# Memory keys and values at the head of the kernel, modulation in eight blocks, value rows behind the second norm

**Trace summary.** The page is one execution under the profiler, slowest core; times in us unless marked ns, Lnnn a source line. Parts: engine busy times, 40 slices in busy tenths (PEclk is TensorE's granted clock), DMA queues, the critical chain, the costliest instruction groups (busy, mean ns, idle before and its releaser), DMA issues.

```text
span 1180.0 us, 14520 instructions; the slowest of 8 cores (1169.9 to 1180.0 us)
## 1 busy us (share of the span) xinstructions
PE 1134.5 (96%) x5900; PEld 926.4 (79%) x5900; DVE 688.8 (58%) x921; ACT 533.7 (45%) x751; POOL 226.2 (19%) x119
## 2 busy tenths in 40 slices
PE   7989999999999999999999998999999999999998
PEld 1378788888888888888878886887778787777886
DVE  1656875295527664486574537534450434797977
ACT  2452434244433443254532245444343435888774
POOL 0213311241224221341122455000001111000000
PEclk9899999999999999999999999999999999999999
DMA  9984422240142313240233243612130217996993
GB/s 273 263 115 158 122 102 107 89 111 19 36 148 71 89 25 119 72 111 27 69 122 122 90 131 120 239 36 107 36 125 1 107 47 245 321 353 239 323 345 159
DMA packets 30770, 159.21 MB, mean 135 GB/s; under 512 B 4968, under 2 KB 5096, under 8 KB 19056
## 3 DMA queue, kind: packets, MB, share of 16 engines
q1 hardware_dynamic: 24656, 130.36, 34.9%
q10 hardware_dynamic: 6048, 27.92, 7.6%
HBM read 148.79 MB, written 4.23 MB: 130 GB/s over the span
## 4 chain that ended last, share of the span: by engine, by line
PE 75%; DVE 11%; DMA 8%; ACT 2%; issue 2%; POOL 1%; SPq 0%; ACTq 0%; DVEq 0%
PE ps L2217 10%; PE ps L2219 10%; PE ps L2218 10%; PE ps L2874 3%; PE ps L2869 3%; PE ps L2864 3%; DMA raw<-in_w_stream_dram 3%; PE ps L2497 3%; PE ps L2232 3%; PE ps L2234 3%; PE ps L2236 3%; PE ps L2474 3%; DMA ctxT<-in_ctx_r_dram 2%; PE ps L2654 2%; PE ps L2656 2%; PE ps L2655 2%
## 5 line engine op out<-in xcount | busy, mean ns | idle before, releaser
L2217 PE MATMUL ps<-act_hi,w_hi 128*128 128x512 f32 x480 | 192.1, 400 | 5.1 <-POOL w_lo L576 3.8
L2219 PE MATMUL ps<-act_hi,w_lo 128*128 128x512 f32 x480 | 188.9, 393 | 0.0
L2218 PE MATMUL ps<-act_lo,w_hi 128*128 128x512 f32 x480 | 188.2, 392 | 0.0
L574 POOL CAST w_hi<-raw 128x1024 fp32r<-128x1024 f32 x39 | 44.1, 1130 | 424.6 <-PE ps L2219 158.7
L2217 PEld LDWEIGHTS ps<-act_hi,w_hi 128*128 128x128 f32 x480 | 90.9, 189 | 22.7 <-POOL w_lo L576 4.2
L2219 PEld LDWEIGHTS ps<-act_hi,w_lo 128*128 128x128 f32 x480 | 90.8, 189 | 20.5
L2218 PEld LDWEIGHTS ps<-act_lo,w_hi 128*128 128x128 f32 x480 | 91.0, 190 | 16.2
L849 ACT ACTIVATE pt_hi<-ps 128x640 fp32r<-128x640 f32 (+1 forms) x64 | 43.5, 679 | 127.5 <-PE ps L2474 127.5
L576 POOL TENSOR_TENSOR w_lo<-raw,w_hi 128x1024 fp32r<-128x1024 f32 x39 | 100.0, 2565 | 3.1
L1706 DVE TENSOR_TENSOR pt_lo<-ps,pt_hi 128x640 fp32r<-128x640 f32 (+1 forms) x64 | 50.5, 789 | 78.2 <-ACT pt_hi L849 78.2
L629 POOL TENSOR_TENSOR bias<-bias,mask 128x1024 f32<-128x1024 f32 x8 | 19.0, 2386 | 218.3 <-DMA mask<-in_mask_t_dram 139.8
(11 more groups left out here) (470 smaller groups left out, 2687.7 us busy)
## 6 DMA issues: line engine op xcount, KB each, us to landing
act<-in_own_halves_dram SPq DMA_DIRECT2D x54, 1024.0 KB, 11.8
raw<-in_w_stream_dram SPq DMA_DIRECT2D x56, 512.0 KB, 3.8
ada<-in_w_ada_dram SPq DMA_DIRECT2D x4, 2048.0 KB, 28.7
res<-in_w_gate_dram SPq DMA_DIRECT2D x8, 512.0 KB, 4.4
rope_sb<-in_rope_dram ACTq DMA_DIRECT2D x4, 1024.0 KB, 5.7
stage<-in_x_t_dram ACTq DMA_DIRECT2D x8, 512.0 KB, 3.6
wa<-in_kv_halves_dram SPq DMA_DIRECT2D x4, 1024.0 KB, 7.3
qw<-in_q_halves_dram SPq DMA_DIRECT2D x4, 1024.0 KB, 8.2
```

Source lines behind the costliest of these rows:

```text
L2217: nc.tensor.matmul(out, wh, xh, start=start, stop=False, skip_group_check=onto)
L2218: nc.tensor.matmul(out, wh, xl, start=False, stop=False, skip_group_check=onto)
L2219: return nc.tensor.matmul(out, wl, xh, start=False, stop=stop, skip_group_check=onto)
```

**Starting point.**

- measured time, median of 3: 1195.58 us (1191.12 to 1278.3)
- span of the profiled execution, slowest core: 1180.0 us (cores 1169.9 to 1180.0)
- TensorE busy: 1134.5 us, 96%
- VectorE busy: 688.8 us, 58%
- ScalarE busy: 533.7 us, 45%
- GpSimd busy: 226.2 us, 19%
- read from HBM: 148.79 MB
- share of TensorE in the chain that ended last: 75%

**Task.**

```python
h = rmsnorm(x, norm_g) * (1 + scale) + shift       # shift, scale, gate = silu(c) @ w_ada + b_ada
proj = h @ w_in                                     # the same for ctx, with c_ctx
x1 = x + gate * (concat(attention, conv) @ w_out)   # first block

h = rmsnorm(x1, g_mix)                              # second block
qa, ka, va, qb, kb, vb, fl, ga, gb = split(h @ w_in_2)
cum = cumsum(log_sigmoid(fl + b_forget))            # forget gate
# differential attention on (qa, ka, va), forgetting attention on (qb, kb, vb), then
x2 = x1 + (sigmoid(ga) * (ya @ w_diff_out) + sigmoid(gb) * (yb @ w_fox_out)) @ w_o
k_mem, v_mem = split(rmsnorm(mem, g_mem_kv) @ w_kv_mem)      # mem: 256 rows x 1024
x3 = x2 + softmax((rmsnorm(x2) @ w_q_mem) k_mem^T / 16) v_mem @ w_o_mem
y = rmsnorm(x3 + relu(rmsnorm(x3) @ w1)**2 @ w2)
```

**Modification.** The memory's 16 weight tiles leave the stream and get a list and a ring of eight slots of their own, in the place of the activations. TensorE computes the memory's keys and values first of all, from unnormalized rows times the gain; VectorE multiplies the reciprocal root in when the products leave PSUM. All low parts of these weights are VectorE's. The modulation is computed in eight blocks of 1 MB (three slots): the eight k-steps of a block go to four groups of 32 PSUM rows, and a product with a selection matrix adds and turns them. Each block is followed by one k-step of the first projection. The context's rows are no longer loaded a second time in another layout. Behind the product with w_out the norm of x1 has no memory tiles beside it: each k-step of the forget gate is followed by that of the first four value rows. Own rows are selected earlier, and buffers and semaphores are renamed or moved to fit.

```diff
...
+            mem_load(0)
+            sp.dma_start(m_raw[:, 4:8, :], mem_t[:, 4:8, :]).then_inc(S["wide_in1"], 16)
+            mem_load(1)
+            sp.dma_start(con[:, :], consts[:, 0:C_COLS]).then_inc(S["tables_in"], 16)
+            for t in range(2, MEM_SLOTS):
+                mem_load(t)
+            x_load(0)
+            x_load(1)
+            mem_load(8)
+            mem_load(9)
+            x_load(2)
+            x_load(3)
+            for t in range(10, 14):
+                mem_load(t)
+            tile_load(0)
             ada_load(0)
-            sp.dma_start(res[:, 0:4, :], x_t[:, 0:4, :]).then_inc(S["x_in"], 16)
+            mem_load(14)
+            mem_load(15)
+            tile_load(1)
             ada_load(1)
-            sp.dma_start(res[:, 4:6, :], x_t[:, 4:6, :]).then_inc(S["kv_in"], 16)
-            sp.dma_start(res[:, 6:8, :], x_t[:, 6:8, :]).then_inc(S["x_rest"], 16)
             ada_load(2)
-            tile_load(0)
-            tile_load(1)
             ada_load(3)
-            sp.wait_ge(S["ada_used"], 1)
-            sp.dma_start(ctxT[:, :, :], ctx_r).then_inc(S["rows_in"], 16)
-            sp.wait_ge(S["rows_in"], 16)
-            sp.wait_ge(S["ada_used"], 2)
+            ada_load(4)
             sp.dma_start(ctxF[:, :, :], ctx_t).then_inc(S["rows_in"], 16)
-            sp.wait_ge(S["c_sig"], 2)
-            sp.dma_start(cond_dram.rearrange("k p -> p k"), cond4[:, :, 0], allow_slow_non_contiguous=True
-                         ).then_inc(S["ada_in1"], 16)
+            ada_load(5)
             tile_load(2)
+            ada_load(6)
+            ada_load(7)
             tile_load(3)
...
+            def mem_high(k):
+                nc.scalar.activation(m_hi[:, k, :], m_raw[:, k, :], ACT.Copy, scale=vec_gain(V_MEMKV, k)
+                                     ).then_inc(S["hi_ready"], 1)
...
+            def mem_low(t):
+
+                dve.wait_ge(S["ring_high"], t + 1)
+                nc.vector.tensor_tensor(act_lo[:, mem_slot(t), :], act_lo_f[:, mem_slot(t), :],
+                                        act_hi[:, mem_slot(t), :].bitcast(F), ALU.subtract).then_inc(S["ring_low"], 1)
...
+            def mem_keys_out(n):
+
+                dve.wait_ge(S["mem_done"], mem_tiles(n, 0))
+                nc.vector.tensor_tensor(mkv[:, n, 0, :, :], bank(mem_bank(n, 0)).rearrange("p (c m) -> p c m", c=2),
+                                        stat_wide("mem", 2), ALU.mult).then_inc(S["mem_out"], 1)
...
+            mem_low(12)
+            mem_values_out(2)
+            mem_low(13)
+            mem_low(14)
+            mem_low(15)
             modulation(0)
-            norm_rstd("x0")
-            ada_lo()
+            mem_values_out(3)
             dve.wait_ge(S["rstd_spread"], 1)
-            for k in range(0, KT, 2):
-                if k == 4:
-                    modulation(1)
+            x_scaled(0)
+            mem_keys_out(3)
+            modulation(1)
+            x_low(0)
+            x_scaled(1)
+            modulation(2)
+            x_low(1)
+            x_scaled(2)
+            stat_sum("ctx")
+            for k in range(3, KT):
+                modulation(k)
+                x_low(k - 1)
                 x_scaled(k)
-                x_scaled(k + 1)
-                x_low(k)
-                x_low(k + 1)
-                if k == 4:
-                    norm_rstd("ctx")
+            x_low(KT - 1)
...
+            def mem_tile(t):
+
+                n, c = t // 4, t % 2
+                a = mem_part(n).index(t // 2 % 2)
+                out = bank(mem_bank(n, a), c * C, c * C + C)
+                hi, lo = (x[:, mem_slot(t), :].rearrange("p (k c) -> p k c", k=KT) for x in (act_hi, act_lo))
+                pe.wait_ge(S["ring_high"], t + 1)
+                if n >= 2 and c == 0:
+                    if a == 0:
+                        pe.wait_ge(S["mem_out"], 2 * n - 3)
+                    else:
+                        pe.wait_ge(S["v_hi"], n - 1)
+                for k in range(KT):
+                    if t == 0:
+                        pe.wait_ge(S["hi_ready"], k + 1)
+                    nc.tensor.matmul(out, hi[:, k, :], m_hi[:, k, :], start=(k == 0), stop=False)
+                for k in range(KT):
+                    if t == 0:
+                        pe.wait_ge(S["lo_ready"], k + 1)
+                    nc.tensor.matmul(out, hi[:, k, :], m_lo[:, k, :], start=False, stop=False)
+                pe.wait_ge(S["ring_low"], t + 1)
+                for k in range(KT):
+                    last = nc.tensor.matmul(out, lo[:, k, :], m_hi[:, k, :], start=False, stop=(k == KT - 1))
+                last.then_inc(S["mem_done"], 1)
...
+            def modulation(j):
+
+                pe.wait_ge(S[f"ada_in{j % ADA_SLOTS}"], 16 * (j // ADA_SLOTS) + 16)
+                if j == 0:
+                    pe.wait_ge(S["c_sig"], 2)
+                    pe.wait_ge(S["rms_ready"], 1)
+                else:
+                    pe.wait_ge(S["ada_rows"], j)
+                for k in range(KT):
+                    g = 32 * (k % 4)
+                    last = nc.tensor.matmul(ps[g:g + 32, 5 * BANK:5 * BANK + W_BLOCK], cond32[:, k, :],
+                                            ada[j % ADA_SLOTS][:, k, :], start=(k < 4), stop=(k >= 4))
+                last.then_inc(S["ada_used"], 1)
+
+            def modulation_turned(j):
+
+                pe.wait_ge(S["ada_rows"], j + 1)
+                if j:
+                    pe.wait_ge(S["ada_step"], 2 * j - 1)
+                for c in range(2):
+                    last = nc.tensor.matmul(turned_block(j)[:, 2 * c:2 * c + 2], mrow[:, j % 2, c * P:(c + 1) * P],
+                                            con[:, C_SEL:C_SEL + 2], start=True, stop=True)
                 last.then_inc(S["ada_turned"], 1)
 
-            pe.wait_ge(S["small_in"], 48)
...
+            pe.wait_ge(S["tables_in"], 16)
+            clock_kept(2)
+            mem_tile(0)
+            mem_tile(1)
+            stat_ones("mem")
+            for t in range(2, 6):
+                mem_tile(t)
+            mem_values_turned(0)
+            for t in range(6, 9):
+                mem_tile(t)
+            mem_values_turned(1)
+            mem_tile(9)
+            mem_tile(10)
             sum_squares("x0")
+            mem_tile(11)
+            mem_tile(12)
+            mem_values_turned(2)
             spread("x0")
+            mem_tile(13)
+            modulation(0)
+            mem_tile(14)
+            modulation_turned(0)
+            modulation(1)
+            mem_tile(15)
+            mem_values_turned(3)
+            modulation_turned(1)
+            modulation(2)
+            for k in range(KT):
                 if k == 0:
+                    tile_ready(T_ATT)
+                    pe.wait_ge(S["mem_out"], 8)
+                    pe.wait_ge(S["v_hi"], 4)
+                last = first_rows(0, k)
+                if k == 2:
+                    tile_ready(T_ATT + 1)
+                if k >= 2 and k < KT - 1:
+                    first_rows(1, k - 2)
+                if k + 2 < KT:
+                    modulation_turned(k + 2)
+                if k + 3 < KT:
+                    modulation(k + 3)
+            last.then_inc(S["tile_done"], 1)
+            first_rows(1, KT - 3)
+            stat_ones("ctx")
+            first_rows(1, KT - 2)
+            first_rows(1, KT - 1).then_inc(S["half_done"], 2)
...
-            linear_pair("out", T_OUT, "mix", 1)
-            sum_squares("mem")
-            linear_pair("out", T_OUT, "mix", 2)
-            spread("mem")
-            linear_pair("out", T_OUT, "mix", 3)
+            for i in range(1, 4):
+                linear_pair("out", T_OUT, "mix", i)
...
-            keys(0, 0)
-            keys(0, 1)
-            values(0, 0)
-            sum_squares("x1")
-            values(0, 1)
-            spread("x1")
-            keys(1, 0)
-            values_turned(0)
-            keys(1, 1)
-            values(1, 0)
-            forget(0)
-            values(1, 1)
-            forget(1)
-            keys(2, 0)
-            forget(2)
-            forget(3)
-            values_turned(1)
-            forget(4)
-            keys(2, 1)
-            forget(5)
-            values(2, 0)
-            forget(6)
-            values(2, 1)
-            forget(7).then_inc(S["fl_proj"], 1)
-            keys(3, 0)
-            values_turned(2)
-            pe.wait_ge(S["fl_exp"], 2)
-            for t in range(NT):
-                last = nc.tensor.transpose(bank(2, 40 * t, 40 * t + 40), negc[:, t * P:(t + 1) * P],
-                                           ident[0:40, 0:40])
-            last.then_inc(S["fl_proj"], 1)
-
-            values(3, 0)
-            values(3, 1)
-            pe.wait_ge(S["fl_z"], 6)
-            rows = logf[:, :, :].rearrange("p t h -> p (t h)")
-            nc.tensor.matmul(bank(1, 0, 64), tri, rows, start=True, stop=False)
-            for d in range(1, NT):
```

(227 more changed lines are left out.)

729 lines of the change are left out of this document (263 added, 466 removed).

**Estimate beforehand.** The prediction took the head, bounded by DMA or TensorE, and TensorE's work in the memory's stage as the path. From 1195.6 us, less 48 saved, plus 24 for the head, it gave 1172 us, 8 times in 10 between 1155 and 1189.

**After the run.** The kernel now needs 0.79% more time.

The kernel takes 1203.62 us (1202.26 to 1205.29), before 1195.14 us: ratio 1.0079, interval 1.0053 to 1.0105. It is slower by some 8 us. In a later comparison on one chip the ratio was 1.0069 (1.0044 to 1.0093). The time lies above the forecast range of 1155 to 1189 us. Executions in which one die fell behind the other are left out of every ratio.

The account below looks back on a forecast made before the run.

Parts of the forecast that it names:

- 48 us saved in the memory's stage: Stage from last residual update to first value row's product: 69 us, less 7 forget gate and 14 open norm, saves 48.
- 20 to 30 us lost in the head: Head before the next projection: memory loads and tiles moved there lengthen it by 20 to 30 us, 24 in the sum.
- 7 for the forget gate: Memory's stage behind the last residual update: the forget gate stays there and takes an estimated 7 us.
- 14 for a norm in the open: Second norm behind the last residual update: no longer hidden, update through first scaling and split take about 14 us.
- near 104 us if the modulation's four row groups overlap: End of the head: if the row groups overlap, DMA with about 24 MB sets it near 104 us.
- TensorE near 114 if they don't: End of the head: without overlap TensorE sets it near 114 us, with about 47 us more of memory tiles.
- The path to the slower side: Head ends near 135 us, blocks waiting in turn, context's norm late, lower clock: about 1200 us; slower by over 2%: 0.07.

**Why the prediction was wrong.**

The forecast was 1172 us: 48 us saved in the memory's stage, 20 to 30 us lost in the head. The kernel takes 1203.62 us for 1195.14. The main cause is that the move is not a saving: the memory's 16 tiles lengthen the head by as much as they leave behind. With everything of the memory left out, the projection behind the head begins at 85.5 us (median of the cores); with it, at 129.9. That is 44.4 us, and the stage that the tiles left became 41.0 us shorter. In time, the kernel without the memory took 1165.62 us where the changed one took 1204.84 on the same chip: 39.2 us are the price of the memory in the head. The rest of the change (modulation in blocks, a late context) costs the remainder, and on that chip the sum is 7.6 us slower than the kernel before (1197.23 us).

**The stage that was left: right in kind, 7 us too much.** The forecast was 69 us less 7 for the forget gate and 14 for a norm in the open, 48 us. From the last update of the residual to the queries of the core's own rows, the first stage that is the same in both kernels, it took 74.2 us for 115.2, so 41.0 us were saved. The norm in the open took 16.2 us for the estimated 14 (736.7 to 752.9 us, the first product behind it). From there to the queries it took 58.0 us, where the value rows took 46.2 before (750.8 to 796.9): the forget gate and what else stands there cost 11.8 us for the estimated 7. Both have the clock in them: TensorE, which had stood still for 4.4 us, ran the sum, the spread and the first products at a granted clock of 0.50, 3.57 us for the 16 instructions of the sum that took 1.8 us of busy time before.

**The head: the failed step.** The forecast took the slowest single resource as the end of the head: DMA, with 24 MB at the 253 to 275 GB/s of before, near 104 us if the modulation's four row groups overlap, and TensorE near 114 if they don't. The row groups do overlap (1.07 us for a block's 16 instructions) and the loads ran faster, 337 GB/s at 24 to 50 us; the next projection still began at 135.7 us on the slowest core. The total of bytes did not set the end: between 62.0 and 73.7 us DMA moved 1 GB/s, since only three slots hold the modulation's blocks and TensorE frees the first behind the fourteenth memory tile. What was left out is the sum of the chain: 13.8 us until the first product, since the constants landed only then; the tiles at 0.86 and then 0.6 of the clock; the stops between them, 4.9 us the longest, in which TensorE stood for high parts that ScalarE made only behind x's squares, and these behind VectorE's adds; and the loop of the next paragraph. The term of "20 to 30 us" measured 51.5 on the slowest cores and 50.2 in the medians.

**Part of the head, the loop of eight: not in the sum.** The blocks themselves are cheap, 1.07 us each on TensorE. But each k-step of the first projection now waits for a block's row on ScalarE, its turn, its sum on VectorE and a low part queued behind it, 5.13 us a step. The first projection went from 23.0 to 43.5 us. Of this the order alone holds 8.8 us: with low parts first and the context's squares later it took 34.7. Without the memory the new head still wins 17.7 us ahead of the projection and loses 23.9 in it; its end is 5.8 us later than before (medians, which do not add up exactly).

**TensorE's products are not the whole of the memory's price.** With seven of eight k-steps of the memory's products left out the kernel took 1179.96 us beside 1187.15 for the kernel before, and the projection began 15.8 us earlier, not 40. High and low parts of the same tiles then held it up (12.3 and 5.8 us of waits), with VectorE busy for 22.93 of 26.10 us. With the memory left out wholly it took 1165.62 beside 1197.23. Loads and splits stand in the head too, and they delay x, whose rows come behind the first eight tiles: ScalarE's first squares of x begin at 29.9 us in the changed kernel and at 10.1 us without the memory.

**The path to the slower side was named:** a head that ends near 135 us because each block waits in turn for its slot and three engines, the context's norm late behind it, a lower clock after the open norm, about 1200 us. That is nearly what came: the head ended at 135.7 us, the late context cost 3.2 us, and the time was 1203.62. It was put down as an outside case, and its reason was only in part the right one: most of the longer head is the memory's tiles, 44.4 us, and not the blocks.

What stays open is the rest of the sum. In the medians of the cores the head is 50.2 us longer, the stretch from the next projection to the last update of x1 takes 602.2 us for 594.9 (3.2 of these 7.3 us are the wait for the late context, and behind it the clock was 0.70 for some 6 us), and the stage behind it is 40.7 us shorter: the queries begin 16.9 us later, and only 8 us are measured. Some of the gap is the choice of profile. The profiled execution of the kernel before was a quick one: its cores have a median span of 1172.2 us, and other executions of that kernel, on a chip with a like clock (0.99), 1176.4. The changed kernel's profile has a clock of 0.97, and no profile of the kernel before was taken on a chip with such a clock, so the rest is not accounted for.

**What to carry to other kernels.**

Work moved to the head is only free if the engine that does it stands idle there, and not merely busy with something slow: here the head was already a chain of loads, one-off steps and slow products that kept TensorE busy for 49.1 of the first 60 us (21.51 and 27.57), and 16 tiles with their own loads and splits went into it in series. Add up the chain of such a head engine by engine, with the start, the waits and the clock after each wait, before taking a total of bytes as its end. When a computation is cut in blocks to start its consumer earlier, put the consumer's ready work ahead of the next block's in each engine's order; here that, with the context's work moved back, was worth 8.8 us of a 43.5 us loop.

**What the runs showed of the hardware.**

- Eight products with 32 columns of the stationary operand, in four groups of 32 PSUM rows, take 1.07 us for 16 instructions of 256 columns; before, with 4 columns of the stationary operand and no groups, 16 instructions of 512 columns took 7.03 us. At half the columns that is 3.3 times faster (7.03 / 2 / 1.07). The Trainium skill, "TensorEngine Tiling (Array Packing)", section "Theoretical Speedup", gives up to 4x where one dimension is 32 or less; the trace agrees.
- Stops of TensorE cost twice in this kernel. Stops of 4.9 and 0.7 us between 50 and 60 us were followed by a granted clock of 0.50 over 56 to 70 us, the 1.2 GHz level, and the eight products of a k-loop took 1.91 us where they took 1.10 in the same kernel at a clock of 1.00. A stop of 4.4 us behind the last update was followed by 0.50 over 741 to 754 us.
- With all eight cores in the same dense products, the granted clock was 0.81 in 28 to 40 us of the changed kernel, 0.82 there when it was run again, and 1.00 over 24 to 50 us on another chip than that of the second run, with the same products in nearly the same order (x's squares, the low parts and the context's squares moved). The Trainium skill, "TensorE: Matmul & The Clock Gate", Part 1, names a peak-current limit of 13/16 of the clock for a whole die once three of its cores run dense matmuls. The 0.81 and 0.82 agree with that level, and the 1.00 shows that dense products on all cores do not always bring it.
- VectorE's adds of two 128x1024 float32 tensors, 1.23 us each alone, took 3.04 and 1.87 us in the changed kernel where GpSimd subtracted a low part of a weight tile at the same time, and 1.24 us between the two.
